# Dot rounds after a value phase: gathers issued slot by slot instead of behind one wait for all slots

## The edit

At each of the three turns GpSimd first waited until TensorE had read all eight slots of the last value round (`values_read`), and then issued the dot rounds. Now the first two dot rounds of such a phase are written out: each gather waits for VectorE's reading of its own slot, and in the first round for TensorE's reading of that slot. The loop begins two rounds later.

```diff
--- before.py
+++ after.py
@@ -524,10 +524,18 @@
                             pool.sem_inc(gather_go, 1)
                             issue(experts_v[layer], i, side, r)
 
-            def values_read(rounds):
-
-                for r in range(RING):
-                    pool.wait_ge(row_pe[r], rounds + 1)
+            def turn_to_dots(layer, t, before):
+
+                first, at = ROUNDS * layer + U_AT[t], ROUNDS * layer + U_AT[t] - COL_AT[t] // RING
+                for side in range(2):
+                    R = first + side
+                    nc.gpsimd.tensor_copy(ixs[:, side, :], GI[:, RING * (R - at):RING * (R - at + 1)]).then_inc(index_set, 1)
+                    pool.wait_ge(index_set, R + 1)
+                    for r in range(RING):
+                        if side == 0:
+                            pool.wait_ge(row_pe[r], before // RING + 1)
+                        pool.wait_ge(row_used[r], R)
+                        issue(experts_u[layer], 0, side, r)
 
             def one_head(h, par):
 
@@ -596,18 +604,18 @@
             dot_rounds(experts_u[0], 0, U_AT[2], V_AT[0])
             value_rounds(0, 0)
             value_rounds(0, 2)
-            values_read(values_before(0, 1) // RING)
-            dot_rounds(experts_u[0], U_AT[1] - PITCH // RING, U_AT[1], V_AT[1])
+            turn_to_dots(0, 1, values_before(0, 1))
+            dot_rounds(experts_u[0], U_AT[1] - PITCH // RING, U_AT[1] + 2, V_AT[1])
             value_rounds(0, 1)
 
             pool.wait_ge(chain_picks, 5)
-            values_read(values_before(1, 0) // RING)
-            dot_rounds(experts_u[1], ROUNDS, ROUNDS, ROUNDS + V_AT[0])
+            turn_to_dots(1, 0, values_before(1, 0))
+            dot_rounds(experts_u[1], ROUNDS, ROUNDS + 2, ROUNDS + V_AT[0])
             value_rounds(1, 0)
             value_rounds(1, 2)
             pool.wait_ge(chain_picks, 9)
-            values_read(values_before(1, 1) // RING)
-            dot_rounds(experts_u[1], ROUNDS + U_AT[1] - PITCH // RING, ROUNDS + U_AT[1], ROUNDS + V_AT[1])
+            turn_to_dots(1, 1, values_before(1, 1))
+            dot_rounds(experts_u[1], ROUNDS + U_AT[1] - PITCH // RING, ROUNDS + U_AT[1] + 2, ROUNDS + V_AT[1])
             value_rounds(1, 1)
 
 
```

## What the kernel has to compute

```python
def peer_ffn(h, w_q, sub_keys, u_emb, v_emb):
    ...
    idx, g = peer_retrieve(hf, w_q, sub_keys)
    ...
    def block(args):
        xb, ib, gb = args
        u = u_emb[ib].astype(jnp.float32)
        act = jnp.einsum("nd,nhkd->nhk", xb.astype(jnp.float32), u)
        wgt = jax.nn.gelu(act, approximate=False) * gb
        v = v_emb[ib].astype(jnp.float32)
        return jnp.einsum("nhk,nhkd->nd", wgt, v)
...
for i in range(DEPTH):
    ...
    yp = yp + peer_ffn(rmsnorm(yp, norm_ffn[i]), peer_w_q[i], peer_sub_keys[i], peer_u[i], peer_v[i])
    ys = ys + peer_ffn(rmsnorm(ys, norm_ffn[i]), peer_w_q[i], peer_sub_keys[i], peer_u[i], peer_v[i])
```

## The kernel as it stood

| | |
|---|---|
| median of 3 runs | 3896.68 us (3896.02 to 3897.59) |
| profiled execution, its own time | 3900.79 us |
| span of its trace | 3898.9 us |
| mean granted TensorE clock | 0.82 |
| busy: PE, DVE, ACT, POOL | 59%, 74%, 12%, 38% of the span |
| share of the chain that ended last: DMA, DVE, PE, issue | 51%, 26%, 15%, 6% |
| packets of the gather queue | 74.5% of 16 DMA engines' span |
| moved | 1404.75 MB, mean 360 GB/s |

### Profiler output for the unedited kernel

One profiled execution on the slowest core, in us unless ns is written; L12 is line 12 of the kernel. 1 busy time (PEld: TensorE's weight loads), 2 busy tenths in 40 slices (PEclk: granted clock), 3 DMA queues, 4 the chain that ended last, 5 costly groups with the idle time before them and its releaser, 6 DMA issues.

```text
span 3898.9 us, 30962 instructions
## 1 busy us (share of the span) xinstructions
PE 2281.7 (59%) x9698; PEld 1390.6 (36%) x9698; DVE 2899.4 (74%) x4162; ACT 456.0 (12%) x901; POOL 1467.4 (38%) x1739
## 2 busy tenths in 40 slices
PE   4667996000087777659499866470189773003776
PEld 2334774000022227559265346360056321001222
DVE  7995038999956567896768767868958767998555
ACT  6662111000000002220000012100000000000000
POOL 4885005434343333222323332223433433434332
PEclk8888998555599998779799988695599997556999
DMA  1002336999999999999999999999999999999998
GB/s 75 16 13 87 138 119 250 389 407 414 427 427 427 427 386 423 426 427 426 416 415 406 384 390 425 426 426 427 428 427 415 409 427 390 428 427 427 427 427 360
DMA packets 197425, 1404.75 MB, mean 360 GB/s; under 512 B 21952, under 2 KB 26304, under 8 KB 26768
## 3 DMA queue, kind: packets, MB, share of 16 engines
q0 software_dynamic: 167008, 1215.18, 74.5%
q1 hardware_dynamic: 30000, 187.74, 11.9%
q10 hardware_dynamic: 288, 0.18, 0.0%
HBM read 1399.77 MB, written 3.24 MB: 360 GB/s over the span
## 4 chain that ended last, share of the span: by engine, by line
DMA 51%; DVE 26%; PE 15%; issue 6%; ACT 1%; POOL 1%; POOLq 0%; DVEq 0%; ACTq 0%
DMA arena<-in_u_dram,ixs 27%; DMA arena<-in_v_dram,ixs 24%; DVE arena L1583 12%; PE ps L915 6%; PE ps L640 3%; PE ps L680 2%; PE ps L813 2%; DVE arena L1427 2%; DVE ps L1603 1%; POOL arena L496 1%; DVE HN L1434 1%; DVE HN L1435 1%; DVE HN L1436 1%; DVE arena L1423 1%; DVE arena L1422 1%
## 5 line engine op out<-in xcount | busy, mean ns | idle before, releaser
L915 PE MATMUL ps<-arena 128*128 128x512 f32 x2304 | 1118.5, 619 | 1195.9 <-DVE arena L1593 1001.5
L1583 DVE CUSTOM_DVE_ANT_0 arena<-arena,ps 128x2048 f32<-128x2048 f32 x556 | 1256.6, 2285 | 195.5 <-DMA arena<-in_u_dram,ixs 179.4
L915 PEld LDWEIGHTS ps<-arena 128*128 128x128 f32 x2304 | 411.2, 193 | 1874.2 <-issue 1359.0
L1603 DVE SCALAR_TENSOR_TENSOR ps<-arena,ps 128x1024 f32<-128x1024 f32 x564 | 726.7, 1289 | 435.8 <-DMA arena<-in_v_dram,ixs 435.7
L496 POOL DMA_INDIRECT arena<-in_u_dram,ixs x560 | 547.2, 977 | 1039.2 <-DVE arena L1583 992.6
L496 POOL DMA_INDIRECT arena<-in_v_dram,ixs x576 | 555.5, 964 | 945.3 <-PE ps L915 798.9
L813 PE MATMUL ps<-HT,W 128*128 128x160 f32 (+1 forms) x3072 | 408.7, 295 | 74.5 <-ACT arena L1201 34.3
L813 PEld LDWEIGHTS ps<-HT,W 128*128 128x128 f32 x3072 | 403.2, 198 | 94.7 <-issue 78.8
L1593 DVE TENSOR_SCALAR arena<-ident,arena 128x128 f32<-128x128 f32 x576 | 163.7, 284 | 57.2 <-PE ps L915 52.9
L841 PE MATMUL ps<-W,arena 128*128 128x128 f32 x1024 | 124.6, 282 | 44.2 <-DVE arena L1708 16.6
L841 PEld LDWEIGHTS ps<-W,arena 128*128 128x128 f32 x1024 | 120.9, 198 | 46.7 <-DVE arena L1708 16.8
(11 more groups left out here) (251 smaller groups left out, 2128.9 us busy)
## 6 DMA issues: line engine op xcount, KB each, us to landing
W<-in_slabs_dram SPq DMA_DIRECT2D x168, 1024.0 KB, 10.1
arena<-in_u_dram,ixs POOLq DMA_INDIRECT x576, 16.5
arena<-in_v_dram,ixs POOLq DMA_INDIRECT x576, 16.7
GB<-in_norms_dram POOLq DMA_DIRECT2D x4, 1024.0 KB, 6.4
arena<-in_s_bc_dram SPq DMA_DIRECT2D x32, 128.0 KB, 2.2
X<-in_x_dram SPq DMA_DIRECT2D x3, 1024.0 KB, 10.8
out_y_dram<-HN SPq DMA_DIRECT2D x2, 1024.0 KB, 6.7
arena<-in_keys_dram POOLq DMA_DIRECT2D x1, 1024.0 KB, 5.1
```

Source lines behind the costliest of these rows:

```text
L915: mm = nc.tensor.matmul(ps[:, 8 - SHARE + b, :], DG[(first + n) % DIAGS], ring[:, r, OWN + BANK * b:OWN + BANK * (b + 1)], start=(n == 0), ...
L1583: V.tensor_tensor_reduce(ring[:, r, :], ring[:, r, :], token, 1.0, 0.0, ALU.mult, ALU.add, AV[:, COL_AT[t] + n:COL_AT[t] + n + 1]).then_in ...
L1603: V.scalar_tensor_tensor(to, row, weight, total, ALU.mult, ALU.add).then_inc(row_used[r], 1)
```

## Forecast, written ahead of the run

The prediction took the DMA engines to bound the kernel from the end of the first stage on. Three turns sum to 20.2 to 22.8 us, likeliest 21: 3896.7 - 21 = 3875.7 us; predicted 3875.5 us, range 3867 to 3884.

## Timing with the edit

The edit hardly moved the run time (-0.46%).

| | before | after |
|---|---|---|
| median | 3896.41 us (6 runs) | 3878.29 us (6 runs, 3874.46 to 3882.19) |
| ratio | | 0.9954, 95% interval 0.9941 to 0.9968 |
| span of the profiled execution | 3898.9 us | 3880.3 us |
| granted TensorE clock, mean | 0.82 | 0.822 |
| busy PE, DVE, ACT, POOL | 59, 74, 12, 38% | 59, 75, 12, 38% |

One of the six runs of before took 5627 us; the ratio leaves it out. By the ratio the change made the kernel 17.9 us faster (12.5 to 23.0 us by the interval).

The account below looks back on a forecast made before the run.

Parts of the forecast that it names:

- The DMA engines bound the kernel at the turns.: From the end of the first stage on, DMA engines limit the kernel, moving 426 to 428 GB/s in most slices.
- Nothing is added on the path.: With each slot's dot gather issued once both engines read its value row, bytes and reads stay the same.
- The size of a hole, 7.6 us from the late first and second row.: Third turn: first dot row 9.03 us after the last value row instead of 2.44, 6.6 us lost; second row 1.0 more.
- The slices of the page: Third turn: its slice shows 390 GB/s beside 427 and 428, over 97.5 us about 8.5 us of lost transfer.
- If the stretch behind a turn follows the chain and not the queue, 5.8 us at turn 1 and 6.8 us at turn 2.: Chain work behind turns one and two moves forward by VectorE's idle time, 5.8 and 6.8 us; if the queue, 7.6 each.
- the second row's 1.0 us: Second dot row follows the first after 3.43 us while the queue refills: 1.0 us lost, added to turn two's chain figure.
- The sum, 20.2 to 22.8 us, likeliest 21.: Gain over all three turns: 5.8 or 7.6 us at turn one, 6.8 or 7.6 at turn two, 7.6 at the third.
- The way to the other side: a lower TensorE clock, or slabs that come later.: Value phase beside the first chain: TensorE loses more than 21 us, ending near 3905 us; chance of slower 0.02.

## Looking back

### Why the prediction was right

The main cause of the outcome is the empty gather queue at the three turns from values to dots. GpSimd did nothing for 18 us there, from its last value gather until TensorE had read the last of the eight slots; then the first dot gather needed 5.5 us to land. Before the change the DMA engines lost 9.7, 8.6 and 8.2 us of transfer at the three turns (20-us windows against 427 GB/s), after it 0.1 us or less, and VectorE's time from the last value row to the first dot row fell from 9.0 to 9.2 us to 3.24. With the old wait put back into the new, written-out form, 2.7 us of the gain were left (interval from 1.2 us slower to 6.2 us faster); with a wait for seven slots instead of eight ahead of the first gather, 9.0 us (4.7 to 12.9). Traces of kernels with and without the old wait at a turn put what it cost at 7.3, 7.2 and 7.3 us (from the last value row ahead of the turn to the first value row behind the dots, three traces of either kind within 1 us of each other), and in the same stretches the written-out form with the old wait gave back 0.2 us in all, the wait for seven slots 8.0 us. So the wait is the cause, not the form of the code.

Point by point:

- *The DMA engines bound the kernel at the turns.* Right: after the change they move 427 GB/s through the third turn, and in the stretch of rows behind it the shift of 18.6 us, which is there 35 rows after the turn, stays to the last row (3885.19 to 3866.58 us).
- *Nothing is added on the path.* Right as far as the runs show. VectorE now falls behind the gathers for a while (at the third turn it has two rows, a 4.5-us addition of samples and a norm to do), but the eight slots hold enough: no window of 20 us around the turns lost more than 0.1 us.
- *The size of a hole, 7.6 us from the late first and second row.* Near: 7.2 to 7.3 us came back at each turn in the traces. The timings of kernels with one turn changed agree with that and could not have decided it: 7.4 us (3.5 to 11.3), 5.1 (1.6 to 8.6) and 9.0 (5.1 to 13.2). The slices of the page gave 8.5 us of lost transfer at the third turn, and windows give 8.2 to 9.7 us over the three, more than came back. Part of that is no waiting of the rows: at the third turn before, the engines moved only 166 GB/s from 3242 to 3246 us, a loss of 2.4 us, although the value rows were read at their usual 2.44 us up to the last one (3245.81).
- *If the stretch behind a turn follows the chain and not the queue, 5.8 us at turn 1 and 6.8 us at turn 2.* That did not come at turn 1: with the chain beside the rows, 7.3 us came back there, as much as at turn 3 with rows alone (7.3). At turn 2 it is 7.2 us, between 6.8 and 7.6. The forecast had also put the second row's 1.0 us into this alternative at turn 2 alone, with no reason why not at turn 1.
- *The sum, 20.2 to 22.8 us, likeliest 21.* The three turns give 21.8 us in the traces. The whole kernel gained 17.9 and 19.1 us in two timings, below the sum, with 21 us inside both intervals, so that they do not show that anything was lost elsewhere. The traces allow a look at two places.

One is the value phase beside the first chain, where TensorE is the busiest engine. The trace of before, by window:

```profile
1890.00:2110.00 220.00, 193.46 (x845) 125.93 (x845) 157.23 (x328) 15.14 (x33) 70.57 (x78) 0.93 1.00 413
```

and after, 8 us sooner:

```profile
1882.00:2102.00 220.00, 192.79 (x833) 125.78 (x834) 155.09 (x324) 15.13 (x33) 69.87 (x77) 0.92 0.99 407
```

TensorE is busy 193 of 220 us in both, and the engines move less than 427 GB/s. The rows, 8.3 us ahead of before when the phase began, were 5.9 us ahead soon after. But the second profile of the same change was 9.2 us ahead at the start of that phase and 11.2 us soon after. From first to last row the phase took 370.4 us before, 371.5 and 366.5 us in the two profiles of the change, and 367.6 and 369.2 us in kernels that kept the old wait ahead of it. So it varies by 5 us from trace to trace, and no loss that belongs to the change is shown in it.

The other is the end. Here are the last 39 us before, in 40 slices:

```profile
GB/s 420 412 437 437 420 429 420 412 445 445 429 412 420 437 429 429 429 420 412 445 412 185 76 25 25 8 0 0 0 0 0 0 0 0 0 0 269 403 403 0
```

and the last 40 us after:

```profile
GB/s 434 410 442 426 434 410 442 418 442 410 434 434 426 434 426 426 418 434 360 221 41 33 25 25 25 33 0 0 0 0 0 0 0 0 0 0 90 426 401 131
```

and the last 40 us of the second profile of the change:

```profile
GB/s 418 410 442 434 418 426 426 442 418 418 434 434 418 434 426 426 418 434 451 410 401 246 66 25 33 25 8 0 0 0 0 0 0 0 0 0 0 393 393 262
```

The last stretch of 400 GB/s in each line is the store of the result. The 25 GB/s ahead of it are about a sixteenth of 427 (26.7): what one of 16 engines moves alone while the others have ended, by this estimate for about 2.5 us before, 5.5 us after and 3.5 us in the second profile (in windows of 0.5 us). The last row is read only when this is over (3885.19 us before). Here is what was moved in 20 us placed alike in all three, from 15.39 us ahead of the start on the last row, without the store. Before, after, and the second profile:

```profile
3869.80:3889.80 20.00, 14.01 (x29) 4.74 (x28) 11.37 (x14) 1.25 (x1) 0.00 (x0) 1.00 0.57 242
3851.19:3871.19 20.00, 14.01 (x29) 4.74 (x28) 11.38 (x14) 1.24 (x1) 0.00 (x0) 1.00 0.44 184
3845.44:3865.44 20.00, 14.01 (x29) 4.74 (x28) 11.38 (x14) 1.24 (x1) 0.00 (x0) 1.00 0.53 223
```

At 242 against 184 and 223 GB/s, 2.7 and 0.9 us of transfer less were left to do at the same distance from the last row: by so much the transfers had won more than the rows. All five kernels that have a hole left at the third turn moved 242 to 251 GB/s in that window, and the one with the third turn alone changed 219. So the late engine goes with the missing third hole, as if a hole let it catch up with the others; that it does so was not tested by itself.

- *The way to the other side: a lower TensorE clock, or slabs that come later.* It did not come: the mean granted clock is 0.82 before and 0.822 after, and 0.93 and 0.92 in the value phase beside the chain, where TensorE was busy the same 193 us.

The Trainium skill, page "DMA: Bandwidth & Descriptors", section "Anatomy of one DMA — SWDGE (gpsimd) path", puts a transfer at about 2.0 us fixed plus its bytes over 436 GB/s; for 1 MiB that is an estimate of 4.4 us. The traces show more for these indirect gathers: 5.5 us from the issue of the first one into an empty queue to its reading, where a full queue delivers one every 2.44 us. That first one was not alone for long, since the next was issued 1.27 us behind it, so the traces do not say how much of the 5.5 us is fixed. The trace decides: a kernel that drains its queue waits 5.5 us here each time.

### What to carry to other kernels

Where a ring of buffers goes from one kind of work to the next, let each refill wait for the readers of its own slot, across the border too: one wait for all slots empties the queue, and costs the time of the first transfer into it (here 5.5 us from issue to reading) beside the wait itself. One transfer of lead, with the index copy out of the way, already gave back 8.0 of 21.8 us here. Price such a hole by the rows on both sides of it: the late first and second row came to 7.6 us, and 7.2 to 7.3 us came back at each turn, also where other work stood behind it. The bytes that the engines did not move (8.2 to 9.7 us before) were too high a price. And where single timings scatter by several microseconds, compare a stretch that several kernels share: these agreed to within 1 us.

### What the runs showed of the hardware

- The 16 DMA engines don't end together: at the end of the gathers 25 GB/s, a sixteenth of 427 and so one engine's share by estimate, were moved for about 2.5 us (before) and for about 5.5 and 3.5 us (two profiles of the change). The Trainium skill, page "DMA: Bandwidth & Descriptors", section "Why a DMA increments its semaphore by 16 and not by 1", says that the engines finish independently and that the data has landed only when all sixteen have counted; the traces agree, as the last row was read only behind those 2.5, 5.5 and 3.5 us.
- An index copy of GpSimd that takes 0.19 us elsewhere took 2.28 us at the third turn after the change (3237.13 to 3239.41), beside a dot row of VectorE with both inputs in SBUF (3237.08 to 3239.36). It took the same 2.28 us at the first two turns (from 1456.28 and 2275.95 us), where it also began 0.04 and 0.05 us behind the first dot row. The Trainium skill, page "SBUF — State Buffer", section "SBUF: two separate sides", says that a VectorE operation with two SBUF inputs and a GpSimd operation that reads SBUF exclude each other until the one that began first ends; the two rows agree to 0.05 us. It cost nothing here, since the queue was full.
